# Streaming an operand's high and low part in one 512-column matmul for six of seven first-stage MLP products

**Profiler page.** One profiled execution on the slowest core, in us unless ns is written; L12 is line 12 of the kernel. 1 busy time (PEld: TensorE's weight loads), 2 busy tenths in 40 slices (PEclk: granted clock), 3 DMA queues, 4 the chain that ended last, 5 costly groups with the idle time before them and its releaser, 6 DMA issues.

```text
span 1248.0 us, 18840 instructions
## 1 busy us (share of the span) xinstructions
PE 1238.0 (99%) x7158; PEld 1080.1 (87%) x7158; DVE 954.8 (77%) x1232; ACT 768.1 (62%) x1064; POOL 297.0 (24%) x330
## 2 busy tenths in 40 slices
PE   9999999999999999999999999999999999999997
PEld 6788888898898988989898889898889889898896
DVE  6588647599778697798666797567898967869678
ACT  6688755577564575665656645456667647456474
POOL 2343653111221112101141212231221122111220
PEclk9999999999999999999999999999999999999999
DMA  7367567788998989974968588879589899898992
GB/s 243 100 135 164 138 148 195 202 212 195 219 225 219 233 185 217 223 218 114 223 136 197 133 226 180 210 156 232 104 221 244 206 199 224 223 233 201 207 220 98
DMA packets 147978, 238.93 MB, mean 191 GB/s; under 512 B 51104, under 2 KB 72872, under 8 KB 147888
## 3 DMA queue, kind: packets, MB, share of 16 engines
q0 software_dynamic: 32352, 102.79, 43.8%
q1 hardware_dynamic: 115232, 134.60, 34.3%
q10 hardware_dynamic: 304, 0.33, 0.1%
HBM read 127.57 MB, written 2.11 MB: 104 GB/s over the span
## 4 chain that ended last, share of the span: by engine, by line
PE 88%; DVE 5%; ACT 2%; DMA 2%; issue 2%; SPq 0%; POOL 0%; POOLq 0%; DVEq 0%; ACTq 0%
PE banks L1042 21%; PE banks L1421 12%; PE banks L1010 11%; PE banks L969 6%; PE banks L1489 6%; PE banks L1211 5%; PE banks L1002 5%; PE banks L1371 5%; PE banks L1151 4%; PE banks L1005 2%; PE banks L1435 2%; PE banks L1313 2%; PE banks L1178 2%; PE banks L1385 1%; DMA raw_tiles<-raw_tiles 1%
## 5 line engine op out<-in xcount | busy, mean ns | idle before, releaser
L2295 DVE TENSOR_TENSOR w<-raw_tiles,w 128x1024 fp32r<-128x1024 f32 x312 | 371.3, 1221 | 54.6 <-ACT w L1631 54.5
L1631 ACT ACTIVATE w<-raw_tiles 128x1024 fp32r<-128x1024 f32 x312 | 315.1, 1051 | 123.7 <-PE banks L1042 59.7
L1042 PE MATMUL banks<-w,arena_q 128*128 128x512 f32 x1332 | 304.0, 389 | 0.0
L3284 POOL DMA_DIRECT2D raw_tiles<-raw_tiles x176 | 152.3, 907 | 627.9 <-DVE w L2295 392.5
L1042 PEld LDWEIGHTS banks<-w,arena_q 128*128 128x128 f32 x1332 | 249.4, 188 | 51.4
L1421 PE MATMUL banks<-w,h_ops 128*128 128x512 f32 x672 | 154.2, 390 | 0.0
L1421 PEld LDWEIGHTS banks<-w,h_ops 128*128 128x128 f32 x672 | 125.6, 188 | 25.7
L1010 PE MATMUL banks<-h_ops,w 128*128 128x256 f32 x1152 | 140.1, 283 | 0.0
L1010 PEld LDWEIGHTS banks<-h_ops,w 128*128 128x128 f32 x1152 | 139.4, 192 | 0.7
L1002 PE MATMUL banks<-h_ops,w 128*128 128x512 f32 x288 | 102.2, 399 | 0.2 <-DVE arena L2566 0.2
L969 PE MATMUL banks<-h_ops,w 128*128 128x256 f32 x672 | 82.0, 284 | 0.0
(11 more groups left out here) (247 smaller groups left out, 1865.5 us busy)
## 6 DMA issues: line engine op xcount, KB each, us to landing
raw_tiles<-raw_tiles POOLq DMA_DIRECT2D x176, 512.0 KB, 5.5
raw_tiles<-in_ffn_w_in SPq DMA_DIRECT2D x64, 512.0 KB, 6.2
raw_tiles<-in_ffn_w_out SPq DMA_DIRECT2D x64, 512.0 KB, 6.5
raw_tiles<-in_odd_w_in SPq DMA_DIRECT2D x32, 512.0 KB, 5.5
raw_tiles<-in_even_w_in SPq DMA_DIRECT2D x48, 256.0 KB, 3.3
raw_tiles<-in_odd_w_in SPq DMA_DIRECT2D x32, 256.0 KB, 5.1
raw_tiles<-in_odd_w_out SPq DMA_DIRECT2D x16, 512.0 KB, 5.9
raw_tiles<-raw_tiles POOLq DMA_DIRECT2D x20, 256.0 KB, 4.1
```

What stands on the lines that cost most here:

```text
L1042: mm = pe.matmul(bank[first + t][:, :], a_ring[a_slot(g, i)][:, a, k, P * t:P * t + P], w_slots[use_slot(use)][:, b, k, :], start=(starts ...
L1631: nc.scalar.activation(w_flat(use_slot(use), 0, half), raws[tile][:, 1024 * half:1024 * half + 1024], ACT.Copy).then_inc(m_hi, 1)
L2295: nc.vector.tensor_tensor(w_flat(use_slot(use), 1, half), raws[use_tile(key)][:, 1024 * half:1024 * half + 1024], w_flat(use_slot(use), 0, ...
L3284: pool.dma_start(raws[dst][:, part], raws[src][:, part], accum_op=ALU.add).then_inc(t_made[value][half], 16)
```

**Starting point.**

| what | before |
|---|---|
| time, median of 3 runs | 1249.66 us (1249.24 to 1250.8) |
| profiled execution: its time, its span | 1249.76 us, 1248.0 us |
| TensorE matmuls (PE) busy | 1238.0 us, 99% |
| TensorE weight loads (PEld) busy | 1080.1 us, 87% |
| VectorE (DVE) busy | 954.8 us, 77% |
| ScalarE (ACT) busy | 768.1 us, 62% |
| GpSimd (POOL) busy | 297.0 us, 24% |
| mean granted TensorE clock | 0.999 of full speed |

**Computes.**

```python
def _squared_relu_mlp(h, w1, w2):
    return jnp.square(jax.nn.relu(h @ w1)) @ w2

def reference(x, ...):
    for layer in range(DEPTH):
        h = _rms_norm(x, norm_mix_g[layer])
        x = x + ...            # mixer of the layer
        h = _rms_norm(x, norm_ffn_g[layer])
        x = x + _squared_relu_mlp(h, ffn_w_in[layer], ffn_w_out[layer])
    return _rms_norm(x, final_g)
```

**Change tried.**

`WIDE` grows from products 1, 2, 3 to products 0, 1, 2, 3, 4 and 6 (product 5 stays narrow). The banks of products 0, 4, 5 and 6 now hold two halves, so VectorE gets eight more additions in each group with `g % CHUNKS` not 0: two `wide_cross`, four `wide_x_cross`, two `wide_last`. ScalarE copies the last sum (`last_copy`) before VectorE adds its other half and ScalarE applies ReLU in SBUF. The order of `w_lo`, `w_hi` and these additions on VectorE and ScalarE changes: the low part for product 1 (`w_lo(stage, 1)`) moves from the end of the group before into the group itself, and other weight parts are put between the additions.

```diff
--- before.py
+++ after.py
@@ -260,7 +260,7 @@
 
 FIRST_X, FIRST_Z, FIRST_Y = 2, 0, 4
 WIDE_X, WIDE_Z = (2, 6), (4, 0)
-WIDE = (1, 2, 3)
+WIDE = (0, 1, 2, 3, 4, 6)
 
 
 def wide_bank(i, b):
@@ -684,7 +684,11 @@
-        cross_added = [sem(f"cross_added{n}") for n in range(2)]
+        low_cross = sem("low_cross")
+        high_cross = sem("high_cross")
+        last_copied = sem("last_copied")
+        last_sum = sem("last_sum")
+        cross_added = [sem(f"cross_added{n}") for n in range(3)]
@@ -987,9 +991,9 @@
                     elif i == 2:
                         pe.wait_ge(h_summed, 6 * g + b + 1)
                     elif i == 3:
+                        pe.wait_ge(cross_added[1], wide_count(g) + b + 1)
+                    elif i == 4:
                         pe.wait_ge(cross_added[0], wide_count(g) + b + 1)
-                    elif i == 4:
-                        pe.wait_ge(part_copied[0], 2 * g + b + 1)
                     else:
                         pe.wait_ge(h_summed, 6 * g + 2 * (i - 4) + b + 1)
                     for m in range(2):
@@ -1009,8 +1013,7 @@
                                 for n, (p, q) in enumerate(PASSES):
                                     mm = pe.matmul(dst[:, 0:256], w_slots[use_slot(use)][:, p, k, c:c + P],
                                                    h_ops[:, H_BLOCK[op], q, k, :],
-                                                   start=(i == 0 and k == 0 and n == 0), stop=(k == 3 and n == 2),
-                                                   skip_group_check=True)
+                                                   start=False, stop=(k == 3 and n == 2), skip_group_check=True)
                     mm.then_inc(p_done, 1)
 
             def second_stage(g, i, t, turned=None):
@@ -1678,6 +1681,12 @@
                 src = wide_part((0, 2, 3)[n], b, LOW) if g % CHUNKS else pair_of(first, b)
                 nc.scalar.activation(hidden_part(j, b, tokens), src, ACT.Copy).then_inc(part_copied[n], 1)
 
+            def last_copy(g, b):
+
+                act.wait_ge(p_done, use_done(first_use(g, 6), b))
+                act.wait_ge(a_lo, 7 * g)
+                nc.scalar.activation(hidden_part(0, b, HIGH), wide_part(6, b, LOW), ACT.Copy).then_inc(last_copied, 1)
+
             def relu(g, n):
 
                 block = a_blocks(1)[("22", "21", "11")[n]]
@@ -1686,11 +1695,14 @@
 
             def relu_last(g, b):
 
+                if g % CHUNKS:
+                    act.wait_ge(last_sum, wide_count(g) + b + 1)
+                    v = hidden_part(0, b, HIGH)
+                    nc.scalar.activation(v, v, ACT.Relu).then_inc(last_relu, 1)
+                    return
                 act.wait_ge(p_done, use_done(first_use(g, 6), b))
-                if g % CHUNKS == 0:
-                    act.wait_ge(hs_lo, 8 * (g // CHUNKS) + 4)
-                src = wide_part(6, b, LOW) if g % CHUNKS else pair_of(FIRST_X, b)
-                nc.scalar.activation(hidden_part(0, b, HIGH), src, ACT.Relu).then_inc(last_relu, 1)
+                act.wait_ge(hs_lo, 8 * (g // CHUNKS) + 4)
+                nc.scalar.activation(hidden_part(0, b, HIGH), pair_of(FIRST_X, b), ACT.Relu).then_inc(last_relu, 1)
 
             def square(g, n):
 
@@ -1739,10 +1751,9 @@
                     part_copy(g, 0, 0)
                     part_copy(g, 0, 1)
                     w_hi_both(stage, 3)
-                    w_hi(stage, 4, 0)
+                    w_hi_both(stage, 4)
+                    part_copy(g, 1, 0)
                     relu(g, 0)
-                    w_hi(stage, 4, 1)
-                    part_copy(g, 1, 0)
                     square(g, 0)
                     part_copy(g, 1, 1)
                     w_hi_both(stage, 5)
@@ -1756,10 +1767,18 @@
                 square(g, 2)
                 operand_hi(g, 0)
                 operand_hi(g, 1)
-                w_hi(stage + 1, 1, 0)
-                relu_last(g, 0)
-                w_hi(stage + 1, 1, 1)
-                relu_last(g, 1)
+                if g % CHUNKS:
+                    last_copy(g, 0)
+                    last_copy(g, 1)
+                    w_hi(stage + 1, 1, 0)
+                    relu_last(g, 0)
+                    relu_last(g, 1)
+                    w_hi(stage + 1, 1, 1)
+                else:
+                    w_hi(stage + 1, 1, 0)
+                    relu_last(g, 0)
+                    w_hi(stage + 1, 1, 1)
+                    relu_last(g, 1)
                 square(g, 3)
                 operand_hi(g, 2)
                 w_hi_both(stage + 1, 2)
@@ -2561,14 +2580,15 @@
 
             def wide_cross(g, n, b):
 
-                v = hidden_part(1, b, (HIGH, LOW)[n])
-                dve.wait_ge(part_copied[n + 1], 2 * g + b + 1)
-                nc.vector.tensor_tensor(v, v, wide_part(n + 2, b, HIGH), ALU.add).then_inc(cross_added[n], 1)
+                i, (j, tokens) = (0, 2, 3)[n], ((0, LOW), (1, HIGH), (1, LOW))[n]
+                v = hidden_part(j, b, tokens)
+                dve.wait_ge(part_copied[n], 2 * g + b + 1)
+                nc.vector.tensor_tensor(v, v, wide_part(i, b, HIGH), ALU.add).then_inc(cross_added[n], 1)
 
             def wide_z(g, b):
 
                 v = hidden_part(0, b, LOW)
-                dve.wait_ge(part_copied[0], 2 * g + b + 1)
+                dve.wait_ge(cross_added[0], wide_count(g) + b + 1)
                 dve.wait_ge(p_done, use_done(first_use(g, 1), b))
                 nc.vector.tensor_tensor(v, v, wide_part(1, b, LOW), ALU.add).then_inc(z_added, 1)
 
@@ -2578,13 +2598,27 @@
                 dve.wait_ge(z_added, wide_count(g) + b + 1)
                 nc.vector.tensor_tensor(v, v, wide_part(1, b, HIGH), ALU.add).then_inc(h_summed, 1)
 
-            def wide_x(g, tokens, b):
+            def wide_x_cross(g, tokens, b):
 
                 low = tokens == LOW
                 v = hidden_part(1, b, tokens)
-                dve.wait_ge(cross_added[1 if low else 0], wide_count(g) + b + 1)
+                dve.wait_ge(cross_added[2 if low else 1], wide_count(g) + b + 1)
+                dve.wait_ge(p_done, use_done(first_use(g, 4), b))
+                nc.vector.tensor_tensor(v, v, wide_part(4, b, HIGH), ALU.subtract).then_inc(low_cross if low else high_cross, 1)
+
+            def wide_x(g, tokens, b):
+
+                low = tokens == LOW
+                v = hidden_part(1, b, tokens)
+                dve.wait_ge(low_cross if low else high_cross, wide_count(g) + b + 1)
                 dve.wait_ge(p_done, use_done(first_use(g, 4 if low else 5), b))
                 nc.vector.tensor_tensor(v, v, wide_part(4, b, LOW), ALU.subtract).then_inc(h_summed, 1)
+
+            def wide_last(g, b):
+
+                v = hidden_part(0, b, HIGH)
+                dve.wait_ge(last_copied, wide_count(g) + b + 1)
+                nc.vector.tensor_tensor(v, v, wide_part(6, b, HIGH), ALU.add).then_inc(last_sum, 1)
 
             def hidden_operand_sum(g, which):
 
@@ -2652,22 +2686,29 @@
                 else:
                     add_product(g - 1, 6, 0)
                     add_product(g - 1, 6, 1)
+                    w_lo_both(stage, 1)
                     w_lo_both(stage, 2)
-                    w_lo_both(stage, 3)
+                    wide_cross(g, 0, 0)
+                    wide_cross(g, 0, 1)
+                    w_lo(stage, 3, 0)
                     wide_z(g, 0)
                     wide_z_cross(g, 0)
+                    w_lo(stage, 3, 1)
                     wide_z(g, 1)
                     wide_z_cross(g, 1)
                     w_lo_both(stage, 4)
-                    wide_cross(g, 0, 0)
-                    wide_cross(g, 0, 1)
-                    w_lo_both(stage, 5)
                     wide_cross(g, 1, 0)
                     wide_cross(g, 1, 1)
-                    w_lo_both(stage, 6)
-                    wide_x(g, LOW, 0)
-                    wide_x(g, LOW, 1)
-                    w_lo_both(stage + 1, 0)
+                    w_lo_both(stage, 5)
+                    wide_cross(g, 2, 0)
+                    wide_cross(g, 2, 1)
+                    w_lo(stage, 6, 0)
+                    for b in range(2):
+                        wide_x_cross(g, LOW, b)
+                        wide_x_cross(g, HIGH, b)
+                        wide_x(g, LOW, b)
+                    w_lo(stage, 6, 1)
+                    w_lo(stage + 1, 0, 0)
                     wide_x(g, HIGH, 0)
                     wide_x(g, HIGH, 1)
                 if g % CHUNKS == 0:
@@ -2680,10 +2721,18 @@
                     hidden_sum(g, 2, 0)
                     hidden_sum(g, 2, 1)
                 hidden_operand_sum(g, S1)
+                if g % CHUNKS:
+                    w_lo(stage + 1, 0, 1)
                 operand_lo(g, 0)
                 operand_lo(g, 1)
-                hidden_operand_sum(g, S2)
-                w_lo_both(stage + 1, 1)
+                if g % CHUNKS:
+                    wide_last(g, 0)
+                    wide_last(g, 1)
+                    w_lo_both(stage + 1, 1)
```

(5 more changed lines are left out.)

**Effect.** About level: a run takes 0.38% more time than it did.

| | before | after |
|---|---|---|
| time, median of 6 runs | 1249.57 us (1249.18 to 1250.8) | 1254.67 us (1253.91 to 1255.25) |
| ratio, 95% interval | | 1.0038 (1.0028 to 1.0048) |
| span of the profiled execution | 1248.0 us | 1252.7 us |

A forecast was written before the change was run, and what follows sets the result against it. The prediction took TensorE to bound the kernel where the change acts: 18 x 0.08 = 1.4 us saved, with the added VectorE work absorbed by holes and slack, gave 1247.9 us, between 1245.8 and 1251.2.

The forecast's parts named there:

- The gain: First stages, TensorE issue slots: 0.08 us a product, 18 products turned wide in six groups, 1.4 us, perhaps 2 or more.
- The shift: Second stage, VectorE: two last additions, 1.3 us, and product 1's later second half push everything behind by about 1.6 us.
- the slack: Second stage, third product's weight parts: a micro-second or two, nearly used up by the shift, but holds; later products alike.
- The way to the other side: Shift exceeds slack by 0.8 us at one product in six groups: 4.8 us lost, 1253.0 us; slower at 0.19.

**Why the prediction was wrong.**

The main cause of the 5.1 us: VectorE is late by 1.5 us in the second stage of each group that streams the wide products, and there the second stage had only 0.56 us to spare. The rest becomes a wait of TensorE, about 0.97 us in each of four groups and 0.8 to 1.1 us in the last group of each MLP, 5.8 us in all. Against that stood a gain of only 0.9 us in the first stages, two of which have a wait of their own. In what follows, the shift is how much later VectorE makes the low part of the third operand (the sum S2) against the second stage's start than in the kernel before.

- The gain was right. It was forecast as 0.08 us for each product that turns wide, 1.4 us for 18 of them, perhaps 2. First stages without a wait went from 39.95 to 40.07 us before to 39.68 us after, 0.09 to 0.13 us for each of three products. With VectorE's and ScalarE's order mended, the stretches from the second group's first stage to the last group's second stage were 1.5 us shorter than before, in both MLPs together; 0.3 us of this is a wait that only before had.
- The shift came out at the forecast size, in part by luck. It was forecast as 1.6 us, 1.3 us for the two new additions of product 6 and the rest for a moved weight part, and the trace shows 1.53 us. But the two do not add up: with the weight parts put back and the additions kept it is 1.36 us, and with the additions left out and the weight parts moved it is 1.94 us.
- The step that failed is the slack. The prediction compared the shift with the weight parts of the third product ("The slack of a micro-second or two is nearly used up, but holds. Parts of later products follow the same pattern."). These parts do hold; no wait of TensorE for a weight part shows in the second stage of group 2. But VectorE also frees a PSUM bank there: products 5 and 6 accumulate onto the bank that holds the sum up to product 4 and then 5, and may start only when VectorE has read that sum. In before, the addition for product 5 ended at 472.28 + 0.68 = 472.96 us, for a product 6 that was due at 440.77 + 6 x 5.44 = 473.4 us. That half a microsecond was the slack that counted, and it was in the timeline of before. In four kernels (the changed one, it without the last additions, it with the weight parts put back, and the kernel before with one more subtraction on VectorE) the shift went from 1.06 to 1.94 us, and the stage of group 2 grew by the shift less 0.53 to 0.58 us. With the additions that free the bank moved ahead of weight parts that are needed later, and no work left out, the stage went from 39.06 back to 38.20 us.
- The way to the other side was named: a shift that exceeds the slack by 0.8 us in each of six groups, 1253.0 us. This came true in size, at another wait than the one that the prediction had looked at. VectorE ran with next to no hole for 25 us behind the place where it was delayed, so the shift could not be made up before product 5.
- What makes the shift has two parts, and each is enough by itself to use up the slack. The two new additions of product 6 (1.2 us on VectorE, with two copies on ScalarE) are one: with the weight parts put back the shift is still 1.36 us, the stage 38.94 us and the kernel 1254.04 us. The moved half of the low part of the stage's first weight is the other: it holds up the DMA that builds the next weight in the same tile by 5.4 us against the stage's start, and S2 now stands behind that weight. With the additions left out VectorE waits 1.67 us for it, the stage grew to 39.48 us and the kernel to 1257.37 us. With both undone the stage is at 38.20 us and the kernel at 1250.12 us, equal to before within 0.1%.
- A wait that the prediction did not have is in the first stage: ScalarE's copy of product 2 out of PSUM stands behind the second half of the weight for product 4. It did so in before, but now that half lands late, ScalarE waits 2.38 us for it in group 2, and TensorE then waits 0.8 us for VectorE's addition of product 2's other half, which needs the copy. By the Trainium skill ("PSUM — Partial Sum Buffer", section "Engine vs sequencer instructions") the queues of ScalarE and VectorE are strictly first in, first out; the trace agrees: the copy starts at 416.78 us, right behind the weight part that began at 415.81 us, and where it was put ahead of that part it started at 415.02 us, when TensorE's product released it. The half lands late, by the traces, because the DMA that builds it is issued 1.1 us later in the stage; it waits for product 2's low part, which now stands behind product 1's on VectorE. No run shows this alone.
- The two waits make up for each other. With only the additions that free the bank moved ahead, the second stage of group 2 gained 0.86 us and the first lost 0.93 us, because the late weight comes no earlier; the kernel took 1255.38 us. With the copy moved ahead too it took 1251.12 us.

Open in part is the rest of 1.6 us between the kernel with both moves and before. Its trace puts it in the last group of each MLP. VectorE's shift of 1.5 us is still there, and it makes the norm that follows late; the stretch from the last second stage to the end took 47.1 us, as it did with a shift of 2.0 us and the norm in its old place, and 45.5 us where the shift was 0.2 us. How much the moved place of the norm adds is not shown. Open too is 0.1 us by which the second stage stays longer (38.20 against 38.10 us) where no wait for the bank is left.

The Trainium skill ("Perfetto Trace Analysis", section "Identifying the Most-Contended Engine") says that matmul busy time is no good measure of how near TensorE is to its limit. The trace agrees: 99% before and after, with 5.8 us of waits added. The weight loads' share, which the page recommends, fell from 87% to 85%, but most of that comes from the change from 48 to 32 loads a product; the waits were found in the idle time ahead of single weight loads.

**What to carry to other kernels.**

When a change moves an engine that runs without holes, ask of every instruction behind the place, up to the next hole, who waits for it: operands and weights, but also the reads that free a PSUM bank, and take the smallest slack among them, not the one nearest to the change. Ask too which DMA waits for a part that is moved to a later place, and who needs what it builds. If a kernel has two causes for one delay, removing one shows nothing or makes it worse; undo each alone and both together. A copy that a product waits for should not stand in a queue behind a weight that is still on its way.

**What the runs showed of the hardware that was not expected.**

At the full granted clock of 1.00, three 256-column matmuls with their weight loads took 5.76 / 16 = 0.36 us. One of 512 and one of 256 columns, for the same columns, took 0.353 us in nearly all pairs of before, and 0.347 us in product 3 of some groups. Leaving out a third of the weight loads thus saved 2 to 4% of a product, although the weight loads had been as busy as the matmuls.

A delay on VectorE passed into TensorE's time one to one beyond a fixed slack: 0.56 us, the same to 0.03 us in four kernels, in the second stage of one group. The size of the slack belongs to this kernel's order of work.
